# A second group's state-space chain with wide products between its parts, and its key transfers one block later

## The edit

The list of the second group is written out anew for the chain: products of `gc`, `gb` and `v` stand between its parts, with the last state-space tile's `oa` products among them. The product for the time steps, `dt`, is made tile by tile (`dta`, then `dt` for the last tile), with other work between, all into one PSUM bank. The parts `s3` and `s3b` become two segments on TensorE. The assumed times in `PE_US` and `DVE_US` are other numbers, VectorE's assumed time may lag by 20 instead of 10, and `BARE`, the products in front of which no gather item is laid, gets `("in", 1, "v", 3)` and the four `oa`. The two transfers of the keys (`KTB`) are issued ahead of the first block of `w_mo` instead of ahead of the third block of `w_mq`; the transfers of the tails and states stay.

```diff
         z = [("z", g, q, t) for t in TG[g] for q in range(2)]
         for c in range(3, 8):
-            s += z[:1] + [("cs", g, c)]
+            s += z[:1] + [("dt", g, 1)] * (c == 3) + [("cs", g, c)]
             z = z[1:]
...
-        s += i("x1", 2) + cs(2) + i("x1", 3) + [("dt", g), ("keep", g, "x1")] + cs(3) + z[0:1] + cs(4) + z[1:2] + cs(5) + z[2:3] + cs(6)
+        s += i("x1", 2) + cs(2) + i("x1", 3) + [("dta", g, 0), ("keep", g, "x1")] + cs(3) + z[0:1] + [("dta", g, 1)] + cs(4) + z[1:2] + [("dt", g, 2)] + cs(5) + z[2:3] + cs(6)
         s += z[3:4] + cs(7) + i("gc", 0, 1, 2)
         vca = lambda m: i("v", m) + [("ca", g, m)]
         oa = [("oa", 1, m) for m in range(4)]
-        s += soft_chain(TG[1], {("s1", 2): z[4:5], ("s2", 2): z[5:6] + i("gc", 3), ("s2", 3): i("gb", 0) + [("s4n", 2)] + i("gb", 1, 2),
-                                ("s2b", 3): i("gb", 3), ("s2", 4): vca(0) + [("s4n", 3)] + vca(1) + vca(2),
-                                ("s2b", 4): vca(3) + [("keep", g, "u")], ("s3", 4): oa[0:1] + [("s4n", 4)] + oa[1:4]})
+        s += [("s1", 2)] + z[4:5] + [("s2", 2)] + z[5:6] + i("gc", 3) + [("s2b", 2), ("s3", 2)] + i("gb", 0) + [("s3b", 2), ("s1", 3)] + i("gb", 1)
+        s += [("s2", 3), ("s4n", 2)] + i("gb", 2) + [("s4", 2)] + i("gb", 3) + [("s2b", 3), ("s3", 3)] + vca(0) + [("s3b", 3), ("s1", 4)] + vca(1)
+        s += [("s2", 4), ("s4n", 3)] + vca(2) + [("s4", 3)] + vca(3) + [("keep", g, "u"), ("s2b", 4), ("s3", 4)] + oa[0:1] + [("s3b", 4)] + oa[1:2]
+        s += [("s4n", 4)] + oa[2:4]
+        s += [("s4", 4)]
...
-PE_US = {"const": 1.0, "turn": 1.3, "memn": 1.6, "in": 4.2, "q": 4.2, "pq": 4.2, "z": 3.8, "o": 3.8, "oa": 2.1, "ob": 2.1, "of": 4.2, "back": 1.0, "mo": 3.8, "kv": 3.8, "s1": 4, "s2": 6,
-         "s3": 8, "s4": 3, "a1": 7, "a2p": 1.5, "a2": 4.5, "sc": 0.9, "dt": 3, "tt": 0.4, "gb": 1.2}
-DVE_US = {"turn": 1.4, "memr": 0.9, "memn": 1.5, "in": 0.3, "ca": 2.1, "cs": 2.2, "dt": 3.5, "s1": 2.6, "s2": 2.4, "s3": 4.8, "s4n": 0.7, "s4": 0.7, "o": 0.45, "ob": 0.45, "of": 0.45, "rs": 0.35, "mo": 0.45,
-          "a1": 3.8, "norm": 1.2, "keep": 0.3, "rt": 1.9, "smd": 0.8, "tt": 0.6, "oh": 1.25, "d": 1.3, "v": 1.3, "final": 1.3}
+PE_US = {"const": 1.0, "turn": 1.3, "memn": 1.6, "in": 4.2, "q": 4.2, "pq": 4.2, "z": 3.8, "o": 3.8, "oa": 2.1, "ob": 2.1, "of": 4.2, "back": 1.0, "mo": 3.8, "kv": 3.8, "s1": 1.9, "s2": 2.0,
+         "s3": 1.1, "s3b": 3.1, "s4": 0.6, "a1": 7, "a2p": 1.5, "a2": 4.5, "sc": 0.9, "dta": 1.85, "dt": 1.85, "tt": 0.4, "gb": 1.2}
+DVE_US = {"turn": 1.4, "memr": 0.9, "memn": 1.5, "in": 0.3, "ca": 2.1, "cs": 1.8, "dta": 0.0, "dt": 2.5, "s1": 1.3, "s2": 0.2, "s3": 1.4, "s2b": 2.1, "s3b": 3.5, "s4n": 0.7, "s4": 0.7, "o": 0.45, "ob": 0.45, "of": 0.45, "rs": 0.35, "mo": 0.45,
+          "a1": 3.8, "norm": 0.9, "keep": 0.3, "rt": 1.9, "smd": 0.8, "tt": 0.6, "oh": 1.25, "d": 1.25, "v": 1.25, "final": 1.3}
 EARLY_STEPS = 5
 PULLED = {("a1", 2): 4, ("a1", 4): 4}
 G0_SLOTS = 29
-BARE = [("in", 1, "gb", 3)]
+BARE = [("in", 1, "gb", 3), ("in", 1, "v", 3)] + [("oa", 1, m) for m in range(4)]
...
-        t_dve = max(t_dve, t_pe - 10) + dve_us(w)
+        t_dve = max(t_dve, t_pe - 20) + dve_us(w)
...
-        return [(("yo", seg[1]), "D"), (("yd", seg[1]), "D"), (("st", seg[1]), "D")]
+        return [(("yo", seg[1]), "D")]
+    if k == "s3b":
+        return [(("yd", seg[1]), "D"), (("st", seg[1]), "D")]
...
                         wait_drained(sp, ("st", NP - 1 + j))
                         sp.dma_start(o[dst], HST[:, j, :]).then_inc(outs, 16)
+                if i == BLOCK_AT[("w_mo", 0, 1)]:
                     wait_job(sp, ("ox", 7))
                     sp.wait_ge(outs, 16 * 5)
                     sp.dma_start(KTB[:, 0], o["mk_t"]).then_inc(kb_in, 16)
...
-            def dt(g):
-                b = open_job(("dt", g))
-                pe.wait_ge(small_in, 16)
-                for i, t in enumerate(TG[g]):
-                    for c in range(DC):
-                        last = pe.matmul(b[0:rows(t), i * HS:(i + 1) * HS], XTg[g][:, c, loc(t)], WDT[:, c, :],
-                                         start=(c == 0), stop=(c == DC - 1))
-                done(last)
+            def dta(g, i):
+
+                t = TG[g][i]
+                b = bank_of(("dt", g))
+                if i == 0:
+                    open_job(("dt", g))
+                    pe.wait_ge(small_in, 16)
+                for c in range(DC):
+                    last = pe.matmul(b[0:rows(t), i * HS:(i + 1) * HS], XTg[g][:, c, loc(t)], WDT[:, c, :],
+                                     start=(c == 0), stop=(c == DC - 1))
+                return last
+
+            def dt(g, i):
+                done(dta(g, i))
...
                     last = pe.matmul(b[0:n, k * 256:(k + 1) * 256], XB[:, 6 + k, cs], HST[:, st, k * 256:(k + 1) * 256],
                                      start=True, stop=True)
                 done(last)
+
+            def s3b(t):
+                n = rows(t)
                 b = open_job(("yd", t))
                 pe.wait_ge(m_done, pos(t) + 1)
                 pe.wait_ge(xdt_done, pos(t) + 1)
```

More of the change, by code:

```diff
@@ L113, in dense @@
         s += [("ca", g, 0), ("ca", g, 1), ("in", g, "x1", 0), ("ca", g, 2), ("in", g, "x1", 1), ("ca", g, 3), ("cs", g, 0),
-              ("in", g, "x1", 2), ("cs", g, 1), ("in", g, "x1", 3), ("dt", g), ("keep", g, "x1"), ("cs", g, 2)]
+              ("in", g, "x1", 2), ("cs", g, 1), ("in", g, "x1", 3), ("dta", g, 0), ("keep", g, "x1"), ("cs", g, 2)]
         z = [("z", g, q, t) for t in TG[g] for q in range(2)]
         for c in range(3, 8):
-            s += z[:1] + [("cs", g, c)]
+            s += z[:1] + [("dt", g, 1)] * (c == 3) + [("cs", g, c)]
             z = z[1:]
@@ L341, in jobs_of @@
     k = seg[0]
+    if k in ("dta", "dt"):
+        return [(("dt", seg[1]), "D")] * (seg[2] == 0)
     if k in ("oa", "of"):
@@ L358, in jobs_of @@
         return [(seg, "A")]
-    if k in ("dt", "o", "mo") or seg == ("tt", 1):
+    if k in ("o", "mo") or seg == ("tt", 1):
         return [(seg, "D")]
@@ L378, in ended_by @@
 def ended_by(seg):
-    if seg[0] == "oa":
+    if seg[0] in ("oa", "dta"):
         return []
+    if seg[0] == "dt":
+        return [(("dt", seg[1]), "D")]
     return [(("ox", seg[2]), "D")] if seg[0] == "ob" else jobs_of(seg)
@@ L1212, in fold @@
                 last.then_inc(fold_done, 1)
-            does = {"const": const, "turn": turn, "memn": memn, "in": in_, "dt": dt, "z": z, "kv": kv,
-                    "s1": s1, "s2": s2, "s3": s3, "s4": s4, "o": o_, "oa": oa, "ob": ob, "of": of, "back": back, "q": q_, "a1": a1, "a2p": a2p, "a2": a2, "mo": mo,
+            does = {"const": const, "turn": turn, "memn": memn, "in": in_, "dta": dta, "dt": dt, "z": z, "kv": kv,
+                    "s1": s1, "s2": s2, "s3": s3, "s3b": s3b, "s4": s4, "o": o_, "oa": oa, "ob": ob, "of": of, "back": back, "q": q_, "a1": a1, "a2p": a2p, "a2": a2, "mo": mo,
                     "pq": pq, "sc": sc, "lk": lk, "tt": tt, "gb": gb, "vd": vd, "fold": fold}
```

## The program it belongs to

```python
def layer(x, mk, mv, ...):
    mix, ... = token_mixer(rmsnorm(x, ln_mix_w), ...)
    x = x + mix
    x = x + cross_attn(rmsnorm(x, ln_mem_w), mk, mv, w_mq, w_mo)
    x = x + peer(rmsnorm(x, ln_ffn_w), w_pq, sub_keys, u_tab, v_tab)

def token_mixer(xn, ...):
    g_b, g_c, v_in, z, xbc, dt = split(xn @ w_in)
    y_a = g_b * causal_dwconv(g_c * v_in)
    xs, Bm, Cm = split(silu(causal_dwconv(xbc) + conv_s_b))
    dtp = softplus(dt + dt_bias)
    acum = cumsum(dtp * A)                                   # in a chunk of tokens
    CB = einsum('lgn,sgn->lsg', Cr, Br)
    y_diag = einsum('lsg,lsgh,sghp->lghp', CB, exp(acum_l - acum_s), xdt)
    y_off = einsum('lgn,ghpn,lgh->lghp', Cr, h_in, exp(acum))
    h = chunk_decay * h + einsum('lgn,lgh,lghp->ghpn', Br, decay, xdt)
    y_b = rmsnorm((y_diag + y_off + d_skip * xs) * silu(z), ssd_norm_w)
    return concat([y_a, y_b]) @ w_out

def peer(xn, ...):   # 8 heads, each adds 16 of 16384 single-neuron experts
    hid = gelu(einsum('td,thkd->thk', xb, u_tab[eidx]))
    return einsum('thk,thkd->td', gate * hid, v_tab[eidx])
```

## The kernel as it stood

| | before |
|---|---|
| median of 3 runs | 1737.42 us (1736.9 to 1750.32) |
| profiled execution, its time | 1744.35 us |
| profiled execution, its span | 1742.5 us |
| TensorE busy, matmuls | 1651.3 us (95%) |
| VectorE busy | 1160.1 us (67%) |
| ScalarE busy | 391.0 us (22%) |
| bytes moved | 553.80 MB, mean 318 GB/s |

### Profiler output for the unedited kernel

One profiled execution on the slowest core, in us unless ns is written; L12 is line 12 of the kernel. 1 busy time (PEld: TensorE's weight loads), 2 busy tenths in 40 slices (PEclk: granted clock), 3 DMA queues, 4 the chain that ended last, 5 costly groups with the idle time before them and its releaser, 6 DMA issues. The chain is left out here.

```text
span 1742.5 us, 19754 instructions
## 1 busy us (share of the span) xinstructions
PE 1651.3 (95%) x6930; PEld 1226.3 (70%) x6930; DVE 1160.1 (67%) x2583; ACT 391.0 (22%) x950; POOL 698.5 (40%) x603
## 2 busy tenths in 40 slices
PE   7999999999978897998899999999999999899997
PEld 6888888887756675887776666666666666566643
DVE  2352111878899587879968998776666666766676
ACT  1142122125303365645720002001000000000101
POOL 1000000223335367415755655554544546544552
PEclk9999999999889998999999999999999999999999
DMA  6524434775669869987999999999999999999996
GB/s 201 184 97 141 158 112 153 270 280 185 238 199 378 305 248 400 357 266 254 364 358 387 406 409 409 409 408 409 409 409 409 406 406 404 387 409 410 409 395 272
DMA packets 224483, 553.80 MB, mean 318 GB/s; under 512 B 15713, under 2 KB 112097, under 8 KB 223617
## 3 DMA queue, kind: packets, MB, share of 16 engines
q0 software_dynamic: 82944, 302.03, 44.9%
q1 hardware_dynamic: 118448, 238.87, 37.2%
q10 hardware_dynamic: 22992, 11.64, 2.3%
HBM read 535.40 MB, written 16.42 MB: 317 GB/s over the span
## 5 line engine op out<-in xcount | busy, mean ns | idle before, releaser
L864 POOL DMA_INDIRECT M<-in_u_tab,IDX x288 | 343.9, 1194 | 647.8 <-DVE IDX L1886 312.8
L871 POOL DMA_INDIRECT M<-in_v_tab,IDX x288 | 350.1, 1215 | 370.1 <-DVE X L1936 292.1
L1193 PE MATMUL PSB<-XN,M 128*128 128x256 f32 x2048 | 467.1, 382 | 11.5 <-ACT M L1434 6.3
L1193 PEld LDWEIGHTS PSB<-XN,M 128*128 128x128 f32 x2048 | 391.5, 192 | 112.1 <-issue 53.3
L1201 PE MATMUL PSB<-M,HST 128*128 128x512 f32 x1024 | 458.3, 593 | 4.1 <-DMA M<-in_v_tab 3.6
L1915 DVE CUSTOM_DVE_ANT_0 M<-M,XN 128x1024 f32<-128x1024 f32 x288 | 351.3, 1221 | 129.4 <-DMA M<-in_u_tab,IDX 128.6
L1936 DVE SCALAR_TENSOR_TENSOR X<-M,PEER,X 128x1024 f32<-128x1024 f32 x256 | 328.1, 1281 | 96.3 <-DMA M<-in_v_tab,IDX 93.4
L913 PE MATMUL PSB<-M 128*128 128x256 f32 (+1 forms) x1520 | 360.4, 397 | 13.3 <-DMA M<-in_w_mq 9.4
L913 PEld LDWEIGHTS PSB<-M 128*128 128x128 f32 x1520 | 290.7, 193 | 72.7 <-DMA M<-in_w_mq 10.2
L1201 PEld LDWEIGHTS PSB<-M,HST 128*128 128x128 f32 x1024 | 193.9, 190 | 205.6 <-issue 189.4
L1434 ACT ACTIVATE M<-PSB 128x256 f32<-128x256 f32 x128 | 48.2, 380 | 624.2 <-PE PSB L1193 617.5
(11 more groups left out here) (235 smaller groups left out, 1129.3 us busy)
## 6 DMA issues: line engine op xcount, KB each, us to landing
M<-in_u_blocks SPq DMA_DIRECT2D x128, 512.0 KB, 6.9
M<-in_v_tab SPq DMA_DIRECT2D x128, 512.0 KB, 6.8
M<-in_w_in SPq DMA_DIRECT2D x24, 1024.0 KB, 6.9
M<-in_w_pq SPq DMA_DIRECT2D x16, 1024.0 KB, 6.9
gate_spill<-M ACTq DMA_DIRECT2D x11, 1024.0 KB, 19.7
M<-gate_spill SPq DMA_DIRECT2D x16, 704.0 KB, 9.4
M<-in_w_out SPq DMA_DIRECT2D x8, 1024.0 KB, 5.2
M<-in_w_mq SPq DMA_DIRECT2D x8, 1024.0 KB, 7.8
```

The source lines that it names most:

```text
L864: pool.indirect_dma_start(out=UA[:, s % RR, :], out_offset=None, in_=utab, in_offset=bass.IndirectOffsetOnAxis(ap=IDX[:, n:n + 1], axis=0) ...
L871: pool.indirect_dma_start(out=VA[:, s % RR, :], out_offset=None, in_=vtab, in_offset=bass.IndirectOffsetOnAxis(ap=IDX[:, n:n + 1], axis=0) ...
L1193: last = pe.matmul(PSB[:, 4 + b % 2, 0:2 * P], UBLK[:, b % SR, c, :], XN[:, 1:3, c * P:(c + 1) * P], start=(c == 0), stop=(c == DC - 1))
```

## On the chip

Faster: a run takes 0.56% less time than it did.

| | before | after |
|---|---|---|
| median of 7 runs | 1740.04 us (1734.25 to 1750.32) | 1729.33 us (1722.74 to 1740.5) |
| ratio of after to before | | 0.9944, 95% interval 0.9917 to 0.9971 |
| span of the profiled execution | 1742.5 us | 1729.7 us |
| TensorE busy | 1651.3 us | 1636.9 us |
| VectorE busy | 1160.1 us | 1160.0 us |

The change makes the kernel faster by 0.56%, some 10 us. VectorE has the same work, TensorE fewer busy microseconds for the same 6930 matmuls: its mean granted clock was 0.983 instead of 0.973.

The account below looks back on a forecast made before the run. Limits were TensorE's waits in the second group's chain and for query weights behind the key transfers. Of 26 us there 17 were expected, with 6 us given back for moved gather items: 1737.4 - 17 + 6 = 1726 us, range 1709 to 1743 us.

Parts of the forecast that it names:

- The wait for the query weights goes: Projection to queries, mostly 560 to 570 us: at most 9.4 us of waiting for weights removed, plus 1.6 us of clock.
- The keys must still land before the scores: Behind the query projection: a limit on the gain, one reason why 17 of 26 us were expected; no size of its own.
- The chain loses waits and gains clock: Second group's state-space chain, 490 to 520 us: at most 9.2 us of TensorE waiting removed, and 5.8 us from the clock.
- its way to a slower kernel: Chain waits only change places and a dozen items beyond the idle time move to the dense part's end: 1752 us.
- Five items lengthen the end of the dense part: Of some ten gather items moved later, VectorE's idle 580 to 600 us takes about half; the others give back 6 us.

## Review

### Why the sum was right, and which of its steps were not

**The main cause is the move of the key transfers.** Done alone it makes the kernel 0.40% faster (1732.93 us, ratio 0.9960, 0.9933 to 0.9986); the rest of the change without it leaves it where it was (1739.43 us, ratio 0.9999, 0.9972 to 1.0026). The full change has 0.56%; the 0.16% between the two are not clear of the noise. Before, SyncE's queue stood 10.0 us for a store of the state to land, sent 2 MB of keys, and only then the third block of query weights. TensorE waited 9.4 us for query weights, 8.5 of them for this block. With the block first, the query products take 34.3 instead of 46.2 us. Two things had held it back. It was issued, by estimate, some 5 us after its buffer came free, and it landed after 21.3 us, against 10.6 us with the keys moved alone and 15.6 us in the full change. No run moves the wait for the store and the keys separately.

**The forecast was 1726 us; measured were 1729.33 us**, 10.7 below the median before, where 11 were expected. The total held, within its range. Its terms held less well.

- *The wait for the query weights goes: right, and a little undersized.* It was put at 9.4 us of waiting and 1.6 us of clock, and 11.9 us went.
- *The keys must still land before the scores, the only limit named on that gain: wrong transfer.* The keys landed in time, at 557.9 us for scores that began at 561.0. The values, which the next product waits for, did not: TensorE waited 9.5 us from 570.7 us on, until the cached values had landed 34.8 us after their issue, and the stretch from scores to values became 7.3 us longer. With the gathers kept away from the query products the same transfer landed in 10.4 us and the wait was gone. SyncE's queue then moved 304 GB/s while the transfer was on its way, with the gathers at 18% of the DMA engines' time; in the changed kernel it was 174 GB/s, with them at 58%. That is a factor of 1.7; the rest of the threefold landing time is that 6.0 instead of 3.2 MB went over that queue meanwhile. The Trainium skill, DMA: Bandwidth & Descriptors, Queues, rings and completion order, has each DMA engine take turns between its queues, a packet at a time; the trace agrees in that both queues kept moving, and SyncE's more slowly beside more gathers. Some 5.7 us of the wait are an avoidable part, by estimate: the product reads only the first transfer of values, landed at 574.5 us, and waits for a semaphore that both count up.
- *The chain loses waits and gains clock: the waits did not go.* Of at most 9.2 us of waiting and 5.8 us of clock there, and 11 us at the weights, 17 together were expected. The two stretches gave 4.0 + 11.9 = 15.9 us, so that size was good. But TensorE's idle time in the chain was 13.8 us before and 13.7 after. The gaps between the chain's own parts (7.4 us) and ahead of the first output product (4.9 us) went, and new ones came: 7.7 us for VectorE's normalization of the previous tile (L1763) and 3.8 us for a weight block. The 4.0 us are all clock: 80.5 busy us at 0.89 became 76.7 at 0.94. That waits in the chain only change places was one half of what the forecast had named as its way to a slower kernel; the other half, a dozen items more at the end of the dense part, did not come about. A `gb` or `v` product between the parts mostly took 4.05 us in the trace, and not some 3 us as was assumed.
- *The clock behind the time-step products: not in the sum at all.* 48 narrow matmuls (128x8) in one run were followed by 6.8 us at mostly half clock, and the same products took 3.5 us longer than with wide ones in between. The page showed it as a granted clock below full where TensorE was busy without a gap, and only stretches with waits were read. With this part alone made, the first group's stretch lost 3.1 and the second's 3.5 us, as in the full change. The first group's share is less sure: its 32 narrow matmuls in one run cost 3.1 us in one trace and 1.5 us in two others. In whole times it is 0.2%, and with 12 runs that is at the edge of the noise (0.9977, 0.9950 to 1.0004).
- *Five items lengthen the end of the dense part, 6 us given back: wrong place.* No item went there: behind the last query-key product the list holds 24 dot products and 24 sums before and after, and the stretch with them took 125.9 and 125.7 us. Seven left the chain, and six more lie between the first product with values and the last normalization. That stretch took 93.0 us with its 43 items (92.5 and 92.9 in two other kernels with 43), and 82.2 to 84.4 us in the five with 36 to 38; 4.6 us came back in the next. So about 4 us were given back for moved items, elsewhere than forecast.

The total came out by luck in part. Two things that the sum did not have nearly cancel: 6.6 us of clock at the time steps and 2.4 us in the stretches between and the output products on one side, 7.3 us of waiting for values on the other. And these are differences of two traces, whose spans differ by 12.8 us, where the medians differ by 10.7.

**What stays open.** Without the key move, the trace of the rest of the change is 12.3 us ahead when the query products begin. Of these it loses 5.9 us in the query products and 8.1 us up to the last normalization, and then wins 9.0 us again; yet its median over 12 runs is that of the kernel before. Each of these stretches is from one trace, and single executions of one kernel differ by several us, so the traces show where time goes and not what the whole is worth. The wait for the query weights was 13.4 instead of 9.4 us in that trace, and 11.8 us with the time steps alone: the third block took 23.5 and 22.8 us to land instead of 21.3. Why it did, no run tells.

### What to carry to other kernels

Look at what stands on a transfer queue ahead of the block that is needed next: a wait for a store to land and two transfers that nobody needed yet cost more here than the chain's new order gave. When such a transfer is moved, work out which transfer is needed next beside the same other traffic, since the wait may reappear one consumer later, and see that a consumer waits only for what it reads. Compare stretches between the same instructions and not between the same times, when the work has moved. And read the granted clock also where TensorE has no gaps: here narrow matmuls in one long run made their wide neighbours slower, and laid apart between wide ones they did not.

### What the runs showed of the hardware

- 48 matmuls of 128x8 in one run took 4.55 us without a gap, and the clock then fell to a mean of 0.56 over 6.8 us. With 16 at a time between wide products of 3.70 us, the clock stayed at 1.00, in all five traces with the products apart; in all three with them in one run it fell. The Trainium skill, TensorE: Matmul & The Clock Gate, Part 1, names 1.2 and 2.4 GHz as the gated clock's two states; the rows agree, with the mean of 0.56 as a mixture of both.
- A transfer of 1 MB on SyncE's queue landed after 10.4 us when that queue moved 304 GB/s, with few gathers beside it, and after 34.8 us when it moved 174 GB/s, with many. The DMA engines moved 372 and 401 GB/s in all meanwhile.
- A 256 KB store of the state, issued at 533.97 us, landed 10.4 us later, and the queue that waited for it sent nothing for 10.0 us. The next block's buffer was not free for about the first half of that time, so only the other half held the block back.
